# A gated depthwise convolution block reordered from chunk pairs to single channel chunks

**Profile.** One profiled execution on the slowest core, in us unless ns is written; L12 is line 12 of the kernel. 1 busy time (PEld: TensorE's weight loads), 2 busy tenths in 40 slices (PEclk: granted clock), 3 DMA queues, 4 the chain that ended last, 5 costly groups with the idle time before them and its releaser, 6 DMA issues.

```text
span 1511.5 us, 24509 instructions
## 1 busy us (share of the span) xinstructions
PE 1436.1 (95%) x10544; PEld 1245.0 (82%) x10544; DVE 949.3 (63%) x1127; ACT 584.3 (39%) x704; POOL 398.8 (26%) x302
## 2 busy tenths in 40 slices
PE   5889999979999999999899999999999998899999
PEld 5888889979999997764477888888886965899999
DVE  7878655466768666867637777255415578586343
ACT  4624345443334364210623322322223447433433
POOL 4995613000003400000002343442320010034553
PEclk9999999989999999999899999999999999999999
DMA  8533333555766565975426654344333400465542
GB/s 260 175 97 110 112 115 117 201 181 187 231 224 235 168 223 178 255 219 135 153 83 220 198 171 164 125 140 153 120 103 112 167 29 2 140 223 170 191 172 82
DMA packets 159540, 239.64 MB, mean 159 GB/s; under 512 B 6960, under 2 KB 129872, under 8 KB 159312
## 3 DMA queue, kind: packets, MB, share of 16 engines
q1 hardware_dynamic: 154640, 233.11, 46.8%
q10 hardware_dynamic: 4800, 5.08, 1.4%
HBM read 227.55 MB, written 1.05 MB: 151 GB/s over the span
## 4 chain that ended last, share of the span: by engine, by line
PE 86%; DVE 8%; ACT 3%; issue 1%; DMA 0%; POOL 0%; SPq 0%; DVEq 0%; ACTq 0%; POOLq 0%
PE bank L2085 25%; PE bank L2086 25%; PE bank L2087 25%; PE bank L2393 2%; DVE wlo L1144 1%; PE bank L2149 1%; PE bank L2561 1%; ACT whi L681 1%; PE bank L2237 1%; PE bank L2550 1%; PE bank L2248 1%; DVE stat L1824 1%; PE bank L2272 1%; PE bank L2400 1%; PE bank L609 0%
## 5 line engine op out<-in xcount | busy, mean ns | idle before, releaser
L2085 PE MATMUL bank<-ahi,whi 128*128 128x256 f32 (+1 forms) x2480 | 794.4, 320 | 25.6 <-POOL alo L625 7.6
L2086 PE MATMUL bank<-alo,whi 128*128 128x256 f32 (+1 forms) x2480 | 785.3, 317 | 0.0
L2087 PE MATMUL bank<-ahi,wlo 128*128 128x256 f32 (+1 forms) x2480 | 784.6, 316 | 0.0
L1144 DVE TENSOR_TENSOR wlo<-raw,whi 128x2048 fp32r<-128x2048 f32 x160 | 367.5, 2297 | 348.3 <-ACT whi L681 348.0
L681 ACT ACTIVATE whi<-raw 128x2048 fp32r<-128x2048 f32 x160 | 306.3, 1914 | 717.1 <-PE bank L2087 717.1
L2085 PEld LDWEIGHTS bank<-ahi,whi 128*128 128x128 f32 x2480 | 479.1, 193 | 70.1 <-issue 27.9
L2087 PEld LDWEIGHTS bank<-ahi,wlo 128*128 128x128 f32 x2480 | 479.3, 193 | 28.9
L2086 PEld LDWEIGHTS bank<-alo,whi 128*128 128x128 f32 x2480 | 479.6, 193 | 27.1 <-issue 0.2
L2052 POOL TENSOR_TENSOR A<-A 128x512 f32 (+1 forms) x48 | 106.8, 2237 | 483.0 <-ACT A L1010 483.0
L2034 POOL TENSOR_TENSOR alo<-A,ahi 128x512 fp32r<-128x512 f32 (+1 forms) x43 | 126.5, 2944 | 354.1 <-ACT ahi L884 354.1
L1506 DVE SCALAR_TENSOR_TENSOR A<-modraw,scc,A 128x1024 f32<-128x1024 f32 x70 | 121.3, 1772 | 0.6
(11 more groups left out here) (301 smaller groups left out, 1209.1 us busy)
## 6 DMA issues: line engine op xcount, KB each, us to landing
raw<-in_w_ff SPq DMA_DIRECT2D x64, 1024.0 KB, 5.2
modraw<-in_w_mod SPq DMA_DIRECT2D x72, 512.0 KB, 4.3
raw<-in_w_in SPq DMA_DIRECT2D x28, 1024.0 KB, 5.1
A<-in_w_mod SPq DMA_DIRECT2D x24, 512.0 KB, 4.7
raw<-in_pw SPq DMA_DIRECT2D x12, 1024.0 KB, 7.4
raw<-in_w_ffn_gate SPq DMA_DIRECT2D x11, 1024.0 KB, 5.2
raw<-in_w_ffn_up SPq DMA_DIRECT2D x11, 1024.0 KB, 5.4
raw<-in_w_ffn_down SPq DMA_DIRECT2D x11, 1024.0 KB, 4.9
```

The costliest lines, as they stand in the source:

```text
L1144: dve.tensor_tensor(wlo[:, k % 2, :], raw[:, (k + 2) % 4, :], whi[:, k % 2, :].bitcast(F32), ALU.subtract).then_inc(wlo_ready, 1)
L2085: pe.matmul(out_, w_hi, a_hi, start=start, stop=False, **kw)
L2086: pe.matmul(out_, w_hi, a_lo, start=False, stop=False, **kw)
L2087: return pe.matmul(out_, w_lo, a_hi, start=False, stop=stop, **kw)
```

**Old kernel.**

| What | Value |
|---|---|
| median of three runs | 1513.14 us |
| the profiled execution, its time | 1513.28 us |
| its span | 1511.5 us |
| TensorE matmuls busy | 1436.1 us (95%) |
| VectorE busy | 949.3 us (63%) |
| ScalarE busy | 584.3 us (39%) |
| last product of block 0 of `pw1` ends, about | 591.6 us |
| last product of block 7 of `pw1` ends, about | 695.6 us |
| mean complete, centring begins | 724.78 us |
| first product of `pw2` | 751.18 us |

**Computes.**

```python
def conv_module(h, w_pw1, w_dw, b_dw, ln_g, ln_b, w_pw2):
    u = h @ w_pw1
    a, gate = jnp.split(u, 2, axis=-1)
    u = a * jax.nn.sigmoid(gate)
    u = lax.conv_general_dilated(
        u, w_dw[:, None, :].astype(u.dtype), window_strides=(1,),
        padding=[(CONV_PAD, CONV_PAD)], dimension_numbers=('NWC', 'WIO', 'NWC'),
        feature_group_count=D_MODEL) + b_dw
    u = jax.nn.silu(layer_norm(u, ln_g, ln_b))
    return u @ w_pw2
```

**Change tried.** The columns of `pw1` are rearranged on the way in, so that each block holds 128 value columns and the 128 gate columns of the same chunk. Every block therefore gives one chunk's gated input. ScalarE takes the sigmoid of a block, issues that chunk's shifted copies, and only then splits a later weight block and copies a modulation row; before, the split came first. The copies go chunk by chunk: 16 for each chunk of half the size, where there were 16 for two chunks. TensorE convolves chunk l - 2 behind block l. VectorE interleaves taps of two chunks. The last modulation turn and four pieces go behind the mean, and the Sqrt table is asked for ahead of the layer norm.

```diff
             if phase == "pw1":
-                return cols(I["pw1"], (D if odd else 0) + 256 * p.h, 256)
+                return cols(I["pw1"], 256 * l, 256)
...
-        def shift_copies(eng, h, j0):
+        def shift_copies(eng, c, j0):
+
+            eng.wait_ge(u_ready, c + 1)
+            if c >= 2:
+                eng.wait_ge(shifted_landed[c % 2], 256 * (c // 2))
+            if c >= 4:
+                eng.wait_ge(conv_done, c - 3)
             for j in (j0, j0 + 1):
                 for q in range(4):
-                    eng.dma_start(shifted[32 * j:32 * j + 32, h % 2, q, :, :, :],
-                                  stage[32 * q:32 * q + 32, h % 2, :, :, j:j + SHIFTW])\
-                       .then_inc(shifted_landed[h % 2], 16)
+                    eng.dma_start(shifted[32 * j:32 * j + 32, c // 2 % 2, q, c % 2, :, :],
+                                  stage[32 * q:32 * q + 32, c // 2 % 2, c % 2, :, j:j + SHIFTW])\
+                       .then_inc(shifted_landed[c % 2], 16)
...
                     for l in range(8):
+                        shift_copies(sync, l, 2)
                         if 1 <= l <= 5:
                             load_mod(22 + 2 * l)
                             load_mod(23 + 2 * l)
...
-                        if l in (4, 6):
-                            load_taps(l)
+                        if 3 <= l < 7:
                             load_taps(l + 1)
-                        if l % 2:
-                            sync.wait_ge(u_ready, l + 1)
-                            if l >= 5:
-                                sync.wait_ge(conv_done, l - 3)
-                            shift_copies(sync, l // 2, 2)
...
         def pw1_bank(l):
-            return 2 * (l % 3)
+            return 2 * (l % 2)
...
-            def copies(h):
-
-                act.wait_ge(u_ready, 2 * h + 2)
-                if h >= 2:
-                    act.wait_ge(conv_done, 2 * h - 2)
-                shift_copies(act, h, 0)
-
             def act_pw1(p):
-                h = p.least // 2
+                l = p.least
+                act.wait_ge(block_done, p.b + 1)
+                if l >= 2:
+                    act.wait_ge(u_ready, l - 1)
+                act.activation(sgc[:, l % 2, :], pb[pw1_bank(l) + 1][:, :], ACT.Sigmoid).then_inc(sig_ready, 1)
+                shift_copies(act, l, 0)
                 ahead(p)
-                if p.least == 3:
-                    mod_rows(2)
-                if p.least % 2:
-                    act.wait_ge(block_done, p.b + 1)
-                    for m in range(2):
-                        n = p.l - 1 + m
-                        if n >= 2:
-                            act.wait_ge(u_ready, n - 1)
-                        act.activation(sgc[:, m, :], pb[pw1_bank(p.least) + m][:, :], ACT.Sigmoid).then_inc(sig_ready, 1)
-                    if p.least == 7:
-                        mod_rows(3)
-                    copies(h)
+                if l in (3, 7):
+                    mod_rows(2 + l // 7)
 
             each_block(act, "pw1", act_pw1, roll=False)
+            act.activation(stat[:, 50:51], epsb, ACT.Sqrt)
...
+            for l in range(8):
+                p = Pos(FIRST["pw1"] + l, l)
+                if l == 0:
                     final_norm()
-                ahead(p)
...
+                else:
+                    for k in range(6):
+                        if l >= 2 and k < VTAPS - 6:
+                            tap(l - 2, 6 + k)
+                        tap(l - 1, k)
+                        if k == 3:
+                            ahead(Pos(p.b - 1, l - 1))
+                if l >= 3:
+                    convolved(l - 3)
+                if l == 7:
+                    for k in range(6, VTAPS):
+                        tap(6, k)
+                conv_input(l)
+            ahead(p)
+            for k in range(VTAPS):
+                if k == 4:
+                    convolved(5)
+                if k == 10:
+                    convolved(6)
+                tap(7, k)
             convolved(7)
-            store_mods(0, 4, 2, 2, 7)
-
...
             for l in range(8):
                 pw1_block(l)
-                if l in (4, 6):
-                    convolve(l - 4)
-                    convolve(l - 3)
+                if l >= 2:
+                    convolve(l - 2)
                 if l == 4:
                     mod_turn(2)
                 if 1 <= l < 7:
                     mod_pieces(18 + 2 * l, 2)
-            convolve(4)
             pe.wait_ge(u_ready, KD)
-            for c in range(2):
+            for c in range(3):
                 channel_sum(c)
-            convolve(5)
-            for c in range(2, 5):
+            convolve(6)
+            for c in range(3, 6):
                 channel_sum(c)
-            mod_turn(3)
-            mod_pieces(32, 2)
-            channel_sum(5)
-            convolve(6)
             convolve(7)
             channel_sum(6)
-            mod_pieces(34, 2)
             channel_sum(7).then_inc(msum_done, 1)
+            mod_turn(3)
+            mod_pieces(32, 4)
```

More of the change, by code:

```diff
@@ L1646, in _ @@
             added = [0]
[L1648 to L1661, removed]
+            tap_end = {}
@@ new lines, in tap @@
+            def tap(c, k):
+                if k == 0 and c == 0:
+                    dve.wait_ge(vtaps_landed, 16)
+                w = vtaps[:, VTAPS * c + k:VTAPS * c + k + 1]
+                src_ = stage[:, c // 2 % 2, c % 2, :, VTAP0 + k:VTAP0 + k + T1]
+                if k == 0:
+                    dve.wait_ge(u_ready, c + 1)
+                    i = dve.tensor_scalar(cacc[:, c, :, :], src_, w, C["convb"][:, c:c + 1], ALU.mult, ALU.add)
+                else:
+                    dve.wait_ge(tap_added, tap_end[c])
+                    i = dve.scalar_tensor_tensor(cacc[:, c, :, :], src_, w, cacc[:, c, :, :], ALU.mult, ALU.add)
+                i.then_inc(tap_added, 1)
+                added[0] += 1
+                tap_end[c] = added[0]
@@ L1663, in convolved @@
             def convolved(c):
                 dve.wait_ge(conv_done, c + 1)
-                dve.wait_ge(tap_added, 2 * VTAPS * (c // 2 + 1))
+                dve.wait_ge(tap_added, tap_end[c])
                 dve.tensor_tensor(cacc[:, c, :, :], cacc[:, c, :, :],
                                   pb[4 + c % 2][:, :].rearrange("p (s t) -> p s t", s=2), ALU.add).then_inc(conv_out, 1)
[L1670 to L1696, removed]
-                    final_norm()
-                ahead(p)
@@ L1700, in _, with conv_input @@
[L1700 to L1707, removed]
+            def conv_input(c):
+                if c == 0:
+                    dve.wait_ge(pad_ready, 1)
+                if c >= 4:
+                    dve.wait_ge(shifted_landed[c % 2], 256 * (c // 2 - 1))
+                dve.wait_ge(sig_ready, 15 + c + 1)
+                dve.tensor_tensor(stage[:, c // 2 % 2, c % 2, :, 15:15 + T1],
+                                  sgc[:, c % 2, :].rearrange("p (s t) -> p s t", s=2),
+                                  pb[pw1_bank(c)][:, :].rearrange("p (s t) -> p s t", s=2),
+                                  ALU.mult).then_inc(u_ready, 1)
@@ new lines, in _ @@
+            for l in range(8):
+                p = Pos(FIRST["pw1"] + l, l)
+                if l == 0:
+                    final_norm()
+                else:
+                    for k in range(6):
[10 more added lines that the diff above has]
+                conv_input(l)
@@ L1716, in _ @@
             dve.reciprocal(rstd[:, 0:128], rstd[:, 0:128]).then_inc(lrstd_ready, 1)
+            store_mods(0, 4, 2, 2, 7)
             dve.wait_ge(lspread_done, 1)
@@ L2373, in pw1_block @@
                     pe.wait_ge(fin_done, 1)
[L2374 to L2377, removed]
+                if l >= 2:
+                    pe.wait_ge(u_ready, l - 1)
                 feature_block(p, KD, lambda m: pb[pw1_bank(l) + m][:, :], 0, 512,
@@ L2384, in convolve @@
                 pe.wait_ge(taps_landed[c % 4], 16 * (c // 4 + 1))
[L2385 to L2388, removed]
+                pe.wait_ge(shifted_landed[m], 256 * (c // 2 + 1))
                 if c >= 2:
@@ L2434, in _ @@
                 if l == 1:
+                    pe.wait_ge(mod_ready, 2)
                     mod_turn(4)
@@ L2712 @@
         w_ffn_down=a["w_ffn_down"][0], w_ple_gate=a["w_ple_gate"][0], w_ple_proj=a["w_ple_proj"][0],
-        pw1=a["conv_w_pw1_2"][0], pw2=a["conv_w_pw2_2"][0], w_qkv=wqkv, w_o=wo,
+        pw1=np.ascontiguousarray(a["conv_w_pw1_2"][0].reshape(D, 2, KD, P).transpose(0, 2, 1, 3)).reshape(D, 2 * D), pw2=a["conv_w_pw2_2"][0], w_qkv=wqkv, w_o=wo,
         w_mod=a["w_mod_2"], w_ff1=a["w_ff1_2"], w_ff2=a["w_ff2_2"])
```

**Estimate beforehand.** TensorE was taken to bound the convolution block, its work moved but not reduced. From 1513.1 us, minus 4.1 of gains plus 5.0 of costs gave 1514.0; likeliest 1513.7, as costs may be partly hidden; range 1509.5 to 1517.0 us.

**Outcome.** Change in run time: +0.21%.

The changed kernel took 1517.14 us (median of 8 executions, 1516.44 to 1518.27), the kernel before, run beside it, 1513.15 us. The two medians are 4.0 us apart. The ratio of the executions is put at 1.0021, 95% interval 1.0012 to 1.0030: slower by 0.2%.

A forecast was written before the change was run, and what follows sets the result against it.

The forecast's parts named there:

- Row copy behind block 3: Hole ahead of the modulation pieces behind block 3, ended by ScalarE's row copy: grows from 2.1 to 4.6 us, cost 2.5.
- The strongest way to the other side: ScalarE's copy issues: half-size issues take half as long, the three costs nearly vanish, and it ends at about 1509.5 us.
- First blocks without a convolution to hide the later split: At the first blocks, no convolution hides the weight split now behind the copies: cost 1 us.
- Sixth channel sum: After the last block, VectorE waits for the same chain before its split and last taps, holding this sum: cost 1.5 us.
- The gains: Pieces and row turn moved behind the mean, 1.25 us hole closed, 0.5 us of the Sqrt table counted: together 4.1 us.

**Why the prediction was nearly right, and what it left out.**

The prediction forecast 1513.7 us, within 0.2% of before, from gains of 4.1 us and costs of 5.0 us; the time was 1517.14 us, 3.4 us above the forecast and 0.14 us above the range's upper end. A loss of 0.6 us was forecast and one of 4.0 us came. The mechanism was foreseen, and every step of the sum can be read in the profile after; what went wrong are one term that was too small and one that was left out. A hole, below, is a stretch in which TensorE waits and does nothing.

The main cause of the outcome is the order on ScalarE. Eight copies are issued behind every block, 5.4 us or more, and the weight split and the modulation row's copy wait behind them. With those two moved ahead of the copies, and nothing else changed, the kernel took 1506.71 us, 10.4 us less than the changed kernel and 0.5% less than the kernel before; with the row copy alone moved it took 1511.38 us. Putting that order into the kernel before, with its pairs and half the copies, made that one 1533.68 us in a single execution; there ScalarE's wait for VectorE's gated product, ahead of the issues, cost as much as the issues.

- **Row copy behind block 3.** The prediction said that the hole ahead of the modulation pieces behind block 3, which wait for ScalarE's row copy, grows by 2.5 us, from 2.1 to 4.6; it grew by 2.4, from 2.3 to 4.7 in the list of waits. Mechanism and size were right: an issue of half the size, assumed at 0.66 us, took 0.627 on the median, so doubling the number nearly doubled ScalarE's time. The strongest way to the other side, an issue at half the time, did not come. The Trainium skill, in "DMA: Bandwidth & Descriptors", section "Issuing engines are not separate DMA queues", says that issuing from several engines saves only the sequencer's time to start a transfer, usually small beside the transfer. Here an issue took 0.627 us on the median and a copy 2.4 us from issue to landing, so it was about a quarter of the transfer; and the eight in a row held up ScalarE's own work for 5.4 us.
- **First blocks without a convolution to hide the later split.** The price was set at 1 us; TensorE waited 2.25 us ahead of block 2 for the split, so this term was too small by 1.25. What was missed is that on VectorE eight operations of the final norm, 3.2 us from 591.07, stand ahead of the first gated product, for which ScalarE's copies wait. The product started at 594.32, 2.3 us after ScalarE's sigmoid had ended, and the eight issues behind it took 6.1 us where 5.3 were counted.
- **Sixth channel sum.** VectorE's last taps come late by the same chain and hold up this sum: priced at 1.5 us, measured 1.7.
- **The gains.** From the end of the last block to the mean the kernel before took 29.2 us with one convolution more (4.43), the kernel after 23.0: 1.8 us gained, that is 3.5 gained less the 1.7 of the sixth sum, as forecast. From the mean to the next matrix 26.4 us became 25.3: 1.1 gained where 0.5 was counted. The Sqrt table, loaded at 717.38, left the chain, 1.28; the variance sum now ends last there and adds 0.5, as foreseen; the remaining 0.3 is a matmul group behind it, 1.17 us in place of 1.49, which in the kernel before ran in a stretch at a clock of 0.81.
- **The step that failed** is one that the sum lacks: it priced a hole by its wait alone. Behind both holes, ahead of block 2 and behind block 3, the profiled execution shows a granted clock of 0.87 and 0.88 in place of 1.00, part of it at the lower of the clock's two levels, and the block behind took some 1.65 us longer each time: 3.3 us together. The Trainium skill, in "TensorE: Matmul & The Clock Gate", section "What's actually happening", gives the two levels as 1.2 and 2.4 GHz, set by how busy the engine has been of late; the trace agrees with the two levels, with product starts 0.43 us apart against 0.23.

The terms as measured, up to the next matrix: +2.4 and +2.25 of holes, +3.3 of clock, -1.8 behind the last block, -1.1 in the norm make 5.05 us, where the two profiles are 4.8 us apart; the block before these stretches ended 0.2 us earlier in the kernel after. With split and row copy ahead of the copies all costs are gone and the gains stand alone: 4.0 us behind the last block and 1.1 in the norm, with the old hole of 2.3, are 7.4 us, and that kernel is 7.1 us below the kernel before.

The part of the clock is read from one profiled execution, and how regular it is stays open. With the row copy alone moved ahead, the hole ahead of block 2 stayed at 2.0 us and full clock followed; that kernel took 1511.38 us, 5.8 us less than the changed one, for a hole of 4.7 us. Over their whole spans the kernels before and after had the same mean granted clock, 0.981 and 0.982, because the kernel before ran at a lower clock in other places, as in the 7 us at 0.51 of a later attention stretch. So the 3.3 us are a cost of these two places in that profile; that they stand in full in the 4.0 us between the medians is not shown.

**What to carry to other kernels.**

What stood behind the eight issues in ScalarE's order waited 5.4 us for them, and also for whatever the first issue waited for: put the operations that other engines wait for (a weight split, a row copy that frees a bank) ahead of a run of issues whose data is wanted only blocks later. Cutting copies in half doubles that time when an issue costs the same at either size, as it did here, so count issues, not bytes. Judge a new order at the first blocks too, where an earlier stage's work still stands in the queue and less work covers the wait.

**What the runs showed of the hardware that was not expected.**

- The issue of a copy on ScalarE's queue took 0.627 us on the median for half the size (71 KB); for the full size (142 KB) it took 0.662 us in the kernel before, and 0.627 us in that kernel with the copies ahead of the split.
- A short hole on TensorE was followed by the lower clock in some places and not in others: 2.25 us ahead of block 2 in the changed kernel, and 0.87 of the clock behind it; 2.0 us at the same place with the row copy moved, and 2.3 us behind block 3 in the kernel before, and 1.00 behind them. What tells these apart was not tried.
